# One arena of ten slots for attention buffers and expert weights, lots written out, gather by one-hot one lot ahead

## The diff under test

- `Arena` replaces the ring: ten slots of 16 KB a partition. Slots 0, 1, 2 hold only weights; 3 and 4 weights and the output projection's columns; 5 to 9 also hold the attention's `qk`, `v`, `bias`, `wts` and the first layer's constants, when no expert is in them. A plan made on the host gives each fill its slot and its semaphore counts.
- Expert weights pass the ten slots in the order `RING_ORDER`. Loads into attention areas wait for the last attention output.
- All lots are written out in place of loops, so slots and addresses are constants.
- The gather becomes a product with the one-hot matrix as weights and 512 columns of `u` moving, a copy that reorders it (VectorE and ScalarE a half each), and eight transposes. Gather and turned weights of the next lot are issued between this lot's gate and up and its down.

The diff, cut to its core:

```diff
-BUILDS = LOTS + 1
-RING = 6
+ARENA = 10
+MIXER = 4
+FIRST = LOT + LOT // 2
+ITEMS = LOTS * FIRST
+RING_ORDER = (0, 1, 2, 9, 5, 6, 7, 8, 3, 4)
+IN_ODD = (3, 4, 0, 1, 2, 9)
+OUT = (3, 4)
...
+class Arena:
+    def __init__(self, nc, ctx):
+        self.t = ctx.enter_context(nc.sbuf_tensor("ring", [P, ARENA, SLOT_COLS], F32))
+        self.landed = [ctx.enter_context(nc.semaphore(f"slot{s}_landed")) for s in range(ARENA)]
+        self.freed = [ctx.enter_context(nc.semaphore(f"slot{s}_freed")) for s in range(ARENA)]
+        self.fills, self.bytes = [0] * ARENA, [0] * ARENA
+        self.at = {}
+    def plan(self, key, slot, transfers):
+        self.bytes[slot] += 16 * transfers
+        self.at[key] = (slot, self.fills[slot], self.bytes[slot])
+        self.fills[slot] += 1
+    def slot(self, key):
+        return self.t[:, self.at[key][0], :]
+    def room(self, sp, key):
+        s, before, _ = self.at[key]
+        if before:
+            sp.wait_ge(self.freed[s], before)
+    def load(self, ins, key):
+        ins.then_inc(self.landed[self.at[key][0]], 16)
+    def arrived(self, eng, key):
+        s, _, total = self.at[key]
+        eng.wait_ge(self.landed[s], total)
+    def done(self, ins, key):
+        ins.then_inc(self.freed[self.at[key][0]], 1)
+    def spent(self, eng, key):
+        s, before, _ = self.at[key]
+        eng.wait_ge(self.freed[s], before + 1)
...
+        A = Arena(nc, ctx)
+        ring = A.t
...
+        def area(s, a, shape):
+            return view(ring[:, s:s + 1, :], a, shape)
+        qk = area(5, 0, [2 * HEADS, T])
+        qT, kT = qk[:, 0:HEADS, :], qk[:, HEADS:, :]
+        v1, v2 = area(6, 0, [TT, 512]), area(6, TT * 512, [TT, 512])
+        swq, swk = area(6, 2 * TT * 512, [4, T]), area(6, 2 * TT * 512 + 4 * T, [T])
+        cs = area(6, 2 * TT * 512 + 5 * T, [2, BLK])
+        bias, left = area(7, 0, [HEADS, BLK]), area(7, HEADS * BLK, [2, BLK])
+        msk = left[0:HEADS, :, :]
+        wts, pt = area(8, 0, [6, BLK]), area(8, 6 * BLK, [4, BLK])
+        first_layer = area(9, 0, [3 * T + BLK])
+        rows = area(9, 3 * T + BLK, [2, BLK])[0:HEADS, :, :]
+        hot = area(9, 3 * T + 3 * BLK, [BLK])[0:BUCKETS, :]
+        kv_weights = area(9, 3 * T + 4 * BLK, [1024])
+        gfinal = area(OUT[0], 0, [D])
...
+        xt = view(scratch, 0, [D])
+        rt = view(scratch, 0, [16, TT, EXPERTS])
+        xg = view(uT, 0, [KD, P])
+        ys = view(uT, D, [2, HALF])
+        part = view(uT, D, [2, HALF])
...
-        rt = view(v1, 0, [16, TT, EXPERTS])
-        sel = view(v2, 0, [TT, P])
-        wsel = view(v2, TT * P, [TT * 2, P])
...
+        for i in range(3):
+            A.plan(("in", 0, i), i, 1)
+        for i in range(2):
+            A.plan(("out", 0, i), OUT[i], 1)
+        for l in range(DEPTH):
+            if l:
+                for i in range(6):
+                    A.plan(("in", 1, i), IN_ODD[i], 1)
+                for i in range(2):
+                    A.plan(("out", 1, i), OUT[i], 1)
+            for i in range(ITEMS):
+                A.plan(("expert", l, i), RING_ORDER[i % ARENA], 2)
+        A.plan("gfinal", OUT[0], 1)
...
+        class Main(Set):
+            def key(self, g, j):
+                return ("expert", self.l, g * FIRST + j)
+            def weights(self, g, j):
+                return A.slot(self.key(g, j))
+            def landed(self, pe, g, j, it):
+                A.arrived(pe, self.key(g, j))
+            def used(self, ins, g, j):
+                A.done(ins, self.key(g, j))
+            def up_done(self, act, g, it):
+                A.spent(act, self.key(g, LOT - 1))
+            def down_done(self, dve, g, it):
+                A.spent(dve, self.key(g, FIRST - 1))
...
+        def by_depth(hf):
+            return xt.rearrange("s (k d) -> s d k", k=KD)[:, HD * hf:HD * (hf + 1), :]
+        def act_tokens(act, q, it):
+            act.wait_ge(q.x_moved, it * 4 + 2)
+            nc.scalar.activation(by_depth(1), bank[3][:, :].rearrange("s (d k) -> s d k", k=KD),
+                                 ACT.Copy).then_inc(q.xt1_ready, 1)
+        def act_lot(act, q, g, it):
+            q.up_done(act, g, it)
             nc.scalar.activation(sil, bank[0][:, 0:FE], ACT.Silu).then_inc(q.silu_ready, 1)
+            if g + 1 < LOTS:
+                act_tokens(act, q, it + 1)
             act.wait_ge(q.y_done, it + 1)
...
+        def dve_tokens(dve, V, q, it):
+            dve.wait_ge(q.x_moved, it * 4 + 1)
+            V.tensor_copy(by_depth(0), bank[2][:, :].rearrange("s (d k) -> s d k", k=KD)).then_inc(q.xt0_ready, 1)
+        def dve_turned(dve, V, q, g, it):
+            gain = par[:, PAR[f"gffn{q.l}"][0]:PAR[f"gffn{q.l}"][1]]
+            dve.wait_ge(q.w_turned, it + 1)
+            V.tensor_copy(wT[:, g % 2, :], bank[1][:, T:2 * T]).then_inc(q.w_ready, 1)
             for hf in range(2):
-                dve.wait_ge(q.gathered, it * 2 + (hf + 1))
+                dve.wait_ge(q.x_moved, it * 4 + (hf + 3))
                 ks = slice(4 * hf, 4 * hf + 4)
-                V.tensor_tensor(xg[:, ks, :], bank[(3, 2)[hf]][:, :].rearrange("p (k s) -> p k s", k=4),
+                V.tensor_tensor(xg[:, ks, :], bank[2 + hf][:, :].rearrange("p (k s) -> p k s", k=4),
                                 gain[:, ks].unsqueeze(2).broadcast_to([P, 4, P]), ALU.mult).then_inc(q.x_ready, 1)
-            dve.wait_ge(q.w_turned, it + 1)
-            V.tensor_copy(wT[:, :], bank[4][:, 0:T]).then_inc(q.w_ready, 1)
-            pick(dve, V, q, n)
-            dve.wait_ge(q.silu_ready, it + 1)
-            V.tensor_tensor(hs, sil, bank[0][:, FE:2 * FE], ALU.mult).then_inc(q.hs_ready, 1)
-            dve.wait_ge(q.hs_turned, it + 1)
-            V.tensor_copy(hT[:, :, :], bank[1][:, 0:2 * P].rearrange("p (j s) -> p j s", j=2)).then_inc(q.h_ready, 1)
-            dve.wait_ge(q.freed[RING - 1], q.free_base[RING - 1] + 1 + it)
-            V.tensor_copy(ys[:, 1, :], bank[5][:, :]).then_inc(q.y1_ready, 1)
+        def dve_lots(dve, V, q, it0):
+            dve_tokens(dve, V, q, it0)
+            dve_turned(dve, V, q, 0, it0)
+            pick(dve, V, q, it0 + 1)
+            for g in range(LOTS):
+                it = it0 + g
+                dve.wait_ge(q.silu_ready, it + 1)
+                V.tensor_tensor(hs, sil, bank[0][:, FE:2 * FE], ALU.mult).then_inc(q.hs_ready, 1)
+                if g + 1 < LOTS:
+                    dve_tokens(dve, V, q, it + 1)
+                dve.wait_ge(q.hs_turned, it + 1)
+                V.tensor_copy(hT[:, :, :], bank[1][:, 0:2 * P].rearrange("p (j s) -> p j s", j=2))\
+                 .then_inc(q.h_ready, 1)
+                if g + 1 < LOTS:
+                    dve_turned(dve, V, q, g + 1, it + 1)
+                if g + 2 < LOTS:
+                    pick(dve, V, q, it + 2)
+                q.down_done(dve, g, it)
+                V.tensor_copy(ys[:, 1, :], bank[5][:, :]).then_inc(q.y1_ready, 1)
+                for hf in range(2):
+                    for tt in range(TT):
+                        dve.wait_ge(q.combined, it * 4 + (2 * hf + tt + 1))
+                        dst = h[:, tt, hf * HALF:(hf + 1) * HALF]
+                        V.tensor_tensor(dst, dst, bank[6 + tt][:, :], ALU.add).then_inc(q.added, 1)
...
+        def pe_tokens(pe, q, it):
+            pe.wait_ge(q.sel_built, it + 1)
             for hf in range(2):
                 for tt in range(TT):
-                    dve.wait_ge(q.combined, it * 4 + (2 * hf + tt + 1))
-                    dst = h[:, tt, hf * HALF:(hf + 1) * HALF]
-                    V.tensor_tensor(dst, dst, bank[6 + tt][:, :], ALU.add).then_inc(q.added, 1)
-        def keep_warm(n, o):
-            for _ in range(n):
-                nc.tensor.matmul(o[:, 0:T], ident, con[:, 0:T], start=True, stop=True)
-        def pe_lot(pe, q, it, it2, odd, n):
-            def mm(o, lhsT, rhs, start, stop, **kw):
-                return nc.tensor.matmul(o, lhsT, rhs, start=start, stop=stop, **kw)
-            pe.wait_ge(q.sel_built, n + 1)
+                    ins = mm_(bank[2 + hf][:, :], sel[:, tt, :], u[:, tt, hf * HALF:(hf + 1) * HALF],
+                              tt == 0, tt == TT - 1)
+                ins.then_inc(q.x_moved, 1)
+            pe.wait_ge(q.wsel_built, it + 1)
+            for tt in range(TT):
+                for i in range(2):
+                    ins = mm_(bank[1][:, T + tt * P:T + (tt + 1) * P], wsel[:, 2 * tt + i, :], ident, i == 0, i == 1)
+            ins.then_inc(q.w_turned, 1)
+        def pe_turn_tokens(pe, q, it):
+            pe.wait_ge(q.xt0_ready, it + 1)
+            pe.wait_ge(q.xt1_ready, it + 1)
             for hf in range(2):
                 for k in range(4):
-                    for tt in range(TT):
-                        src = u[:, tt, :].rearrange("p (d k) -> p k d", k=KD)[:, 4 * hf + k, :]
-                        ins = mm(bank[(3, 2)[hf]][:, k * P:(k + 1) * P], src, sel[:, tt, :], tt == 0, tt == TT - 1)
-                ins.then_inc(q.gathered, 1)
```

(284 more changed lines are left out.)

126 lines of the change are left out of this document (50 added, 76 removed).

## What the kernel has to compute

```python
def hier_moe(u, w_group, b_group, w_router, b_router, w_gate, w_up, w_down):
    uf = u.reshape(-1, D)
    ...
    # g_sel: best of 4 groups; top_i: best 2 of its 8 experts; combine: (tokens, 32) gates, two per token
    def chunk(args):
        xc, cc = args
        h = silu(einsum('nd,edf->nef', xc, w_gate)) * einsum('nd,edf->nef', xc, w_up)   # d 1024, f 256
        h = h * cc[..., None]
        return einsum('nef,efd->nd', h, w_down)
    ...

def reference(x, ...):
    h = x
    for layer in range(2):
        u = rms_norm(h, norm_mix[layer])
        h = h + (even_mixer if layer % 2 == 0 else odd_mixer)(u, ...)
        u = rms_norm(h, norm_ffn[layer])
        h = h + hier_moe(u, ...)
    return rms_norm(h, norm_final)
```

## Baseline

| | before |
|---|---|
| time, median of 3 (us) | 798.14 (797.86 to 799.62) |
| profiled execution: its time / its span (us) | 798.96 / 797.1 |
| PE busy / DVE busy / ACT busy (us of the span) | 677.4 / 251.2 / 112.3 |
| granted TensorE clock, mean of the span | 0.922 |
| DMA moved (MB), over the span (GB/s) | 240.19, 301 |

### One profiled run, no edit

How to read it: one execution, slowest core, us unless ns; L and a number is a source line. 1 busy time by engine, 2 the same in 40 slices (tenths; PEclk the granted TensorE clock), 3 DMA queues, 4 the chain that set the end, 5 groups by cost and what they waited for, 6 DMA issues and landing times.

```text
span 797.1 us, 9259 instructions
## 1 busy us (share of the span) xinstructions
PE 677.4 (85%) x3532; PEld 402.9 (51%) x3532; DVE 251.2 (32%) x759; ACT 112.3 (14%) x266; POOL 10.8 (1%) x12
## 2 busy tenths in 40 slices
PE   6997896898898898895899976988898898889884
PEld 4885445453454353351777744547265255255251
DVE  2328516223223223224100048226223223222224
ACT  2027403001001001002000046112000000000001
POOL 1020000000000000000000000000000000000000
PEclk9999999898999898999899998998899898998897
DMA  9995222299999999999843442032599999999981
GB/s 364 420 371 223 107 105 106 102 417 422 417 414 422 416 415 422 416 415 429 324 170 147 136 180 92 16 111 101 213 416 404 420 415 419 419 416 419 418 360 55
DMA packets 41039, 240.19 MB, mean 301 GB/s; under 512 B 3776, under 2 KB 3968, under 8 KB 22704
## 3 DMA queue, kind: packets, MB, share of 16 engines
q1 hardware_dynamic: 39152, 233.09, 72.3%
q0 software_dynamic: 1600, 6.32, 2.1%
q10 hardware_dynamic: 256, 0.37, 0.1%
HBM read 238.69 MB, written 4.22 MB: 305 GB/s over the span
## 4 chain that ended last, share of the span: by engine, by line
PE 80%; DVE 13%; issue 3%; ACT 2%; DMA 1%; DVEq 0%; SPq 0%; ACTq 0%
PE bank L555 50%; PE bank L1081 26%; DVE v L516 2%; PE bank L1097 2%; PE bank L590 1%; DVE wts L988 1%; DVE v L507 1%; DVE v L511 1%; DVE hT L538 1%; DVE bias L536 1%; DVE u L900 1%; DVE cs L1006 1%; DMA h<-in_x 1%; ACT u L773 1%; ACT wts L826 0%
## 5 line engine op out<-in xcount | busy, mean ns | idle before, releaser
L555 PEld LDWEIGHTS bank<-v,u 128*128 128x128 f32 x512 | 124.2, 334 | 6.8 <-issue 3.3
L555 PE MATMUL bank<-v,u 128*128 128x128 f32 x512 | 122.9, 400 | 0.7 <-DVE v L511 0.7
L555 PE MATMUL bank<-ring,bias 128*32 128x512 f32 x896 | 113.1, 594 | 0.0
L555 PE MATMUL bank<-ring,hT 128*32 128x512 f32 x512 | 89.1, 859 | 9.8 <-DVE hT L538 9.8
L1081 PE MATMUL bank<-uT,ring 128*128 128x256 f32 x400 | 88.6, 384 | 0.0
L1081 PEld LDWEIGHTS bank<-uT,ring 128*128 128x128 f32 x400 | 77.0, 193 | 11.4 <-issue 0.7
L555 PE MATMUL bank<-bias,v 128*128 128x512 f32 x128 | 62.2, 618 | 0.0
L555 PE MATMUL bank<-qk,bias 128*32 128x512 f32 x128 | 56.4, 594 | 0.9 <-DVE bias L530 0.9
L555 PEld LDWEIGHTS bank<-ring,hT 128*32 128x32 f32 x512 | 21.1, 151 | 68.6 <-issue 61.7
L1081 PE MATMUL bank<-ring,u 128*128 128x512 f32 x128 | 55.5, 594 | 0.0
L590 PE MATMUL bank<-con,bias 128*128 128x128 f32 x32 | 9.7, 399 | 51.9 <-DVE bias L536 51.9
(11 more groups left out here) (145 smaller groups left out, 544.9 us busy)
## 6 DMA issues: line engine op xcount, KB each, us to landing
ring<-in_down SPq DMA_DIRECT2D x64, 1024.0 KB, 15.1
ring<-in_gate SPq DMA_DIRECT2D x56, 1024.0 KB, 12.3
ring<-in_up SPq DMA_DIRECT2D x56, 1024.0 KB, 14.4
ring<-in_stream SPq DMA_DIRECT2D x12, 2048.0 KB, 20.4
qk<-in_gate SPq DMA_DIRECT2D x8, 1024.0 KB, 19.5
qk<-in_up SPq DMA_DIRECT2D x8, 1024.0 KB, 17.9
bias_rows<-short_rows POOLq DMA_DIRECT2D x2, 1536.0 KB, 27.7
ring<-in_stream SPq DMA_DIRECT2D x2, 1024.0 KB, 8.5
```

The costliest lines, as they stand in the source:

```text
L555: return nc.tensor.matmul(o, lhsT, rhs, start=start, stop=stop, **kw)
```

## Forecast, written ahead of the run

The prediction took DMA's weight stream to bound the expert stages: about 208 us each against 228, 20 us a layer less, 2 us given back, twice 18 is 36: about 762 us, range 748 to 778.

## On the chip

Change in run time: -3.9%.

| | before | after |
|---|---|---|
| time, median (us) | 798.88 (797.86 to 800.40, 4 runs) | 767.36 (766.02 to 770.13, 4 runs) |
| profiled execution, span (us) | 797.1 | 765.6 |
| PE busy / DVE busy (us) | 677.4 / 251.2 | 615.4 / 260.7 |
| granted TensorE clock, mean of the span | 0.922 | 0.91 |
| first expert stage, first gate product to last addition (us) | 145.79 to 374.01: 228.2 | 144.41 to 355.39: 211.0 |

The ratio is 0.9608 (0.9576 to 0.9640): 31.5 us less, and the spans differ by 31.5 us too. The stages give 17.2 and 17.7 us. The first stage starts 1.4 us earlier. 2.8 us are lost between the stages and 2.0 us after the second.

What follows compares the result with a forecast made beforehand.

Steps and rivals of the forecast that it cites:

- TensorE's share: Expert stage: TensorE's need falls from 29.79 to 25.3 us a lot, 4.5 us less; 16 lots would give 72 us.
- down: Product in each expert lot on TensorE, kept at 5.94 us in the sum of 25.3 us.
- the eight transposes: New in each expert lot, at most 4 x 0.69 = 2.8 us, standing in the wait for VectorE.
- What DMA allows: Expert stage: ten slots full at the start, other 38 take 190 us; stage about 208 us, now 228.
- the 10 us set for the last two items: Stage end: down and combine of the last lot add 10 us after the 190 us of loading.
- Before the first lot: Ahead of each layer's first lot: a longer chain gives 2 us a layer back.
- written-out code inside the lots would wait for instructions behind a full DMA: Slower case, 0.05: TensorE or VectorE waits 5 us in each of 16 lots, eating the 72 us; about 805 us.
- the forecast of 36 us less: Whole kernel: 20 us a layer saved in the stage, 2 us given back, twice 18 is 36.

## Looking back

### Why the prediction was right, and where it was off

**The main cause.** An expert stage is bounded by the stream of weights, 100.7 MB a layer at some 417 GB/s, and the 31.5 us come from three more slots of 2.1 MB being full when a stage begins, together with a lot that is short enough on TensorE to make use of them. With at most seven slots filled ahead, as before, and all the rest of the change, the kernel took 797.3 us; with ten slots and the long lot of before, 796.5 us; with both, 767.4 us; with neither, 798.9 us. So neither part alone is worth more than 0.5%, and both give 3.9%. The first three have their lots written out; what that gives by itself no run separates. With half the bytes left out of 38 of a layer's 48 items (an item is what fills one slot) it took 665.3 us and TensorE never waited for weights.

The Trainium skill's page "DMA: Bandwidth & Descriptors" gives, in its section on bandwidth, 425 GB/s for a 16 MB load with one core alone at work. The trace agrees with the rate, at 417 GB/s. What sets this rate, no run here shows.

**TensorE's share: the direction held, the term was mis-sized.** The prediction let TensorE's lot fall from 29.8 to 25.3 us and said that 72 us would follow if nothing else stood in the way. It fell to 20.4 us. Of the terms, down took 3.64 us and not 5.94, and the eight transposes 1.07 and not 2.8. Down had been read at the wrong clock: in the kernel before it followed a wait of 3.25 us and ran at a granted clock of 0.50 (1.2 GHz) at first; without the wait it runs at 1.00. Windows of one down, two of the kernel before and one of the changed kernel:

```profile
275.43:277.50 2.07, 2.07 (x12) 0.59 (x16) 0.00 (x0) 0.00 (x0) 0.00 (x0) 0.50 0.98 408
277.50:281.30 3.80, 3.80 (x24) 0.71 (x16) 0.00 (x0) 0.60 (x1) 0.00 (x0) 0.66 1.04 433
...
157.35:161.00 3.65, 3.65 (x34) 1.02 (x33) 3.16 (x11) 0.60 (x1) 0.00 (x0) 1.00 1.02 416
```

This miss cost the forecast nothing, since the stream, not TensorE, ends a stage: with tokens gathered after the combine and not one lot ahead, a lot took 22.8 us and the kernel the same 767.9 us.

**What DMA allows: the limit held; the sum came out 3 us short a layer, in part by luck.** The prediction let 38 items of 5.0 us land after the first gate slot was read, 7 us into the first lot, and added 10 us for down and combine of the last lot: 208 us a stage. Measured were 211.0 and 211.2 us, but the end of a stage has another path. The last lot's gate and up waits for its fourth expert, the 36th item, and the last two items, its down weights, land beside it: down then waits for VectorE alone (0.52 us).

```profile
336.38 9.46 PE L677 MATMUL bank<-ring,uT 128*32 128x512 f32 x64 [7.57 <-DMA ring<-in_up]
...
347.83 3.64 PE L677 MATMUL bank<-ring,hT 128*32 128x512 f32 x32 [0.52 <-DVE hT L656]
```

In the first layer it was 7.1 us to the first read, 184.8 us to that landing (151.5 to 336.3 us, 5.13 us for each of 36 items), 9.5 us of gate and up, and 9.5 us to the last addition. An item was mis-sized by 0.13 us, 4.8 us in all; the 10 us set for the last two items happened to be as long as the last gate and up, which the sum did not have behind the stream.

**Before the first lot: wrong sign.** The prediction charged 2 us a layer for a longer chain of product, copy and transposes ahead of the first lot. The first gather began at 138.01 us in place of 137.96 and its lot at 144.41 in place of 145.79: the chain was 1.4 us shorter, since the 512-column products (3.67 us) and the transposes (1.07 us) undercut the old gather (7.90 us), even with the turned weights (1.05 us) and two short waits between. The kernel before, and then the changed one:

```profile
137.96 7.90 PE L555 MATMUL bank<-v,u 128*128 128x128 f32 x32 [0.71 <-DVE v L511]
145.79 7.07 PE L555 MATMUL bank<-ring,bias 128*32 128x512 f32 x64
...
138.01 3.67 PE L677 MATMUL bank<-u,sel 128*128 128x512 f32 x8 [0.81 <-DVE sel L616]
141.52 1.05 PE L677 MATMUL bank<-con,wsel 128*128 128x128 f32 x8
142.91 1.07 PE L699 MATMUL bank<-con,scratch 128*128 128x128 f32 x8 [0.34 <-ACT scratch L488]
144.41 7.07 PE L677 MATMUL bank<-ring,uT 128*32 128x512 f32 x64 [0.44 <-DVE uT L641]
```

**Missing: the jump at the end of a stage.** The prediction feared that written-out code inside the lots would wait for instructions behind a full DMA, and no lot shows it: the early ones took 20.4 us though the DMA engines were full (share 1.02 from 154 to 172 us). It cost time in one place that had no term: after the last addition each engine jumps over the later rounds, now eight lots of straight code. VectorE started 6.14 us late after the first stage and 2.80 us after the second. With one lot written out there the same kernel took 759.0 us, 8.4 us less. The longer of the two delays fell where the DMA engines were full (share 1.00), the shorter where they were nearly idle (0.06); whether that makes the difference, no run separates.

The Trainium skill's page "Runtime: NRT & Kernel Launch", section "Instruction fetch mechanics", says that a taken branch to code outside the small window already fetched must wait for that code to be brought in by DMA. The trace agrees as far as it goes: with the shorter jump the 6.14 us became 0.85 us, and in each of the two long gaps the trace has two instruction loads by DMA. Which engine these loads served, the trace does not show.

**The sum.** Against the forecast of 36 us less, the two stages fell short by 5.1 us (34.9 in place of 40), the first gathers gained 6.8 us (2.8 less in place of 4 more), and what is left of the stretches behind the stages lost 6.2 us (4.8 us there in all, with 1.4 us of the second gather's gain taken out): 31.5 us. Errors of 6.8 us and of 11.3 us thus stand against each other, and that the total came within 6 us of the forecast (767.4 for 762) is in part luck; that the stream ends a stage is not.

### What to carry to other kernels

When the DMA engines are full in a stage, ask what was loaded before it began: each slot more that can be filled in an earlier, idle stretch takes its whole transfer time off the end (here 30 us for six slots, three in each layer, 5 us a slot), but only as long as the consumer is faster than the stream. Test both parts alone, as here each looked worthless without the other. Keep code that is rarely entered short, even where the hot loop is written out.

### What the runs showed of the hardware

TensorE's granted clock fell to 0.50 after waits such as 3.25 and 10.07 us, and the work behind them paid: one down took 5.94 us behind a wait of 3.25 us (5.57 us in the mean of all 16) and 3.64 us without one, and gate and up took 9.95 us behind a wait of 10.07 us and 7.07 us without. The windows of the changed kernel around that wait:

```profile
203.00:215.80 12.80, 2.84 (x7) 0.71 (x5) 2.76 (x4) 0.00 (x0) 0.00 (x0) 0.70 1.01 416
215.90:220.00 4.10, 4.08 (x20) 1.12 (x24) 0.00 (x0) 0.00 (x0) 0.00 (x0) 0.50 1.02 409
220.00:225.80 5.80, 5.80 (x48) 1.52 (x40) 0.00 (x0) 0.00 (x0) 0.00 (x0) 0.85 1.04 421
225.80:231.00 5.20, 5.07 (x25) 2.95 (x22) 1.80 (x4) 1.44 (x2) 0.00 (x0) 1.00 1.01 419
```

A duration copied from a profile thus carries the wait ahead of it: shortening the wait shortened the next step as well.
